# Zero matmuls ahead of the first data, a start loaded in smaller parts, and token loads some steps sooner

### What is the reference?

```python
for i in range(DEPTH):                        # DEPTH = 2
    q, k, v, mq, gate = split_proj(jnp.einsum('bld,de->ble', x, w_in[i]), SPLIT[i])
    o_mix = mixer(q, k, v)                    # A for layer 0, B for layer 1
    o_mem = memory_attention(mq, mem, w_mkv[i])
    y = concatenate([o_mix, o_mem]) * silu(gate)
    x = layer_norm(ALPHA * x + einsum('ble,ed->bld', y, w_out[i]), ln_g[i], ln_b[i])

def memory_attention(mq, mem, w_mkv):
    mk, mv = jnp.split(jnp.einsum('bmd,de->bme', mem, w_mkv), 2, axis=-1)
    ...
```

### Which lines change?

GpSimd fills an unused weight buffer with zeros at the start, and TensorE multiplies those zeros 17 times, waits for the first half piece's high part, and multiplies them 3 times more before its first real matmul; the results go to a bank that the first real matmul into it starts anew. The memory is loaded and split in six parts instead of five, the second weight piece in two halves like the first, and the order of the loads at the start is changed so that each half piece is followed by one memory part. The loads of the token chunks are issued zero to three steps sooner, and most of their splits zero to two steps sooner.

```diff
-MEM_PARTS = ((0, 1), (1, 2), (2, 4), (4, 6), (6, 8))
+MEM_PARTS = ((0, 1), (1, 2), (2, 3), (3, 4), (4, 6), (6, 8))
+IN_HALVES, MEM_FIRST = 2, 4
 X_STAGES, REST_STAGES = 12, 2
-X_LOADS = (2, 4, 6, 8, 10, 12, 14, 15, 16, 17, 18, 19, 20, 21, 22, 23)
-X_STEPS = (9, 11, 13, 15, 17, 19, 21, 22, 20, 21, 22, 23, 24, 24, 25, 25)
+X_LOADS = (2, 3, 5, 7, 8, 10, 11, 12, 13, 14, 15, 16, 17, 18, 19, 20)
+X_STEPS = (8, 10, 12, 14, 16, 18, 19, 20, 20, 21, 21, 22, 22, 23, 24, 25)
 X_STEPS = tuple(max(X_STEPS[:i + 1]) for i in range(len(X_STEPS)))
 REST_AT, REST_EVERY = 30, 3
 CONSTANTS_AT, SPILL_AT = 36, 44
...
-        first_in, first_hi, first_lo = sem("first_in"), sem("first_hi"), sem("first_lo")
+        half_in = [sem(f"half_in{i}") for i in range(IN_HALVES)]
+        half_hi, half_lo = sem("half_hi"), sem("half_lo")
+        spare_zeroed = sem("spare_zeroed")
...
                 nc.sync.dma_start(y_dram[a], gate[a % 2]).then_inc(y_stored[a % 2], 16)
-            nc.sync.dma_start(raw[:, 0, 0:HALF], weights[0, :, 0:HALF]).then_inc(first_in, 16)
-            for i in range(len(MEM_PARTS)):
+            def load_memory(i):
                 nc.sync.dma_start(mem_raw[:, mem_part(i)], mem_cols[:, mem_part(i)]).then_inc(mem_in[i], 16)
-                if i == 0:
-                    nc.sync.dma_start(raw[:, 0, HALF:D], weights[0, :, HALF:D]).then_inc(raw_in[0], 16)
-                if i in (2, 3):
-                    load_piece(i - 1)
+
+            def load_first_half(n):
+                nc.sync.dma_start(raw[:, n, 0:HALF], weights[n, :, 0:HALF]).then_inc(half_in[n], 16)
+
+            def load_second_half(n):
+                nc.sync.dma_start(raw[:, n, HALF:D], weights[n, :, HALF:D]).then_inc(raw_in[n], 16)
+
+            for n in range(IN_HALVES):
+                load_first_half(n)
+                load_memory(2 * n)
+                load_second_half(n)
+                load_memory(2 * n + 1)
+            load_piece(2)
+            load_memory(4)
+            load_memory(5)
             nc.sync.dma_start(ident[:, :], identity).then_inc(ident_in, 16)
             for n in range(AHEAD):
                 load_piece(RAW + n)
...
         @block.gpsimd
         def _(pool):
+            nc.gpsimd.memset(w_spare[:, 1, 0:MEM].bitcast(F32), 0.0).then_inc(spare_zeroed, 1)
             nc.gpsimd.memset(a_zero, 0.0).then_inc(zeroed, 1)
             nc.gpsimd.memset(power[:, 0:1], -0.5).then_inc(zeroed, 1)
             pool.wait_ge(zeroed, 2)
...
                                              v_stage[:, first:first + size], ident[:, :])
                 mm.then_inc(t_ready, 1)
+            def zeros_multiplied(n):
+                zeros = w_spare[:, 1, 0:MEM]
+                for _ in range(n):
+                    nc.tensor.matmul(TB[0][:, 0:MEM], zeros[:, 0:P], zeros, start=True, stop=True)
+
+            def before_the_first():
+                pe.wait_ge(spare_zeroed, 1)
+                zeros_multiplied(17)
+                pe.wait_ge(half_hi, 1)
+                zeros_multiplied(3)
+
             def first_layer_steps():
+                before_the_first()
                 for T in range(A_STEPS):
                     for U, unit in enumerate(UNITS_A):
                         if unit.first <= T < unit.first + 2:
...
                 layer, k = divmod(step, KC)
                 n = step // 2
-                if step == 0:
-                    pe.wait_ge(first_lo, 1)
+                if step % 2 == 0 and n < IN_HALVES:
+                    pe.wait_ge(half_lo, n + 1)
                 else:
                     pe.wait_ge(w_lo, n + 1)
                 part = [first for first, _ in MEM_PARTS]
...
         @block.scalar
         def _(act):
-            def first_weights():
-                act.wait_ge(first_in, 16)
-                nc.scalar.copy(w_of(0)[:, 0, 0:HALF], raw[:, 0, 0:HALF]).then_inc(first_hi, 1)
+            def weight_half_high(n):
+                act.wait_ge(half_in[n], 16)
+                nc.scalar.copy(w_of(n)[:, 0, 0:HALF], raw[:, n, 0:HALF]).then_inc(half_hi, 1)
             def weight_high(n):
                 if n >= PIECES:
                     return
-                cols = slice(HALF if n == 0 else 0, D)
+                cols = slice(HALF if n < IN_HALVES else 0, D)
                 act.wait_ge(raw_in[raw_slot(n)], 16 * raw_count[n])
                 if n == FIRST_MEM:
...
                 nc.scalar.copy(sparse_out, OB[0][:, SPARSE:2 * SPARSE]).then_inc(sparse_low, 1)
             def first_layer_steps():
-                first_weights()
-                memory_high(0)
-                weight_high(0)
-                memory_high(1)
-                memory_high(2)
-                weight_high(1)
-                memory_high(3)
+                for n in range(IN_HALVES):
+                    weight_half_high(n)
+                    memory_high(2 * n)
+                    weight_high(n)
+                    memory_high(2 * n + 1)
                 for T in range(A_STEPS):
                     for key in events.get(("A", T - 1), ()):
                         if key[0] != "fill":
...
                         memory_values_high(T - MEM_AT)
                     for n in splits.get(("A", T), ()):
                         weight_high(n)
-                    if T == 0:
-                        memory_high(4)
+                    if MEM_FIRST + T < len(MEM_PARTS):
+                        memory_high(MEM_FIRST + T)
                     due = tile_at(T, LAG_EXP)
                     if due is not None:
                         exponential(*due)
...
             def weight_low(n):
                 if n >= PIECES:
                     return
-                cols = slice(HALF if n == 0 else 0, D)
+                cols = slice(HALF if n < IN_HALVES else 0, D)
                 dve.wait_ge(w_hi, n + 1)
                 if n == FIRST_COLUMNS:
                     dve.wait_ge(pv_done, PV_A)
...
                     times_gate(cols.start, n, OB[half][:, 0:n]).then_inc(y_done, 1)
             def first_layer_steps():
-                dve.wait_ge(first_hi, 1)
-                less(w_of(0)[:, 1, 0:HALF], raw[:, 0, 0:HALF], w_of(0)[:, 0, 0:HALF]).then_inc(first_lo, 1)
-                memory_low(0)
-                weight_low(0)
-                memory_low(1)
-                memory_low(2)
-                weight_low(1)
-                memory_low(3)
+                for n in range(IN_HALVES):
+                    dve.wait_ge(half_hi, n + 1)
+                    less(w_of(n)[:, 1, 0:HALF], raw[:, n, 0:HALF], w_of(n)[:, 0, 0:HALF]).then_inc(half_lo, 1)
+                    memory_low(2 * n)
+                    weight_low(n)
+                    memory_low(2 * n + 1)
                 dve.wait_ge(zeroed, 2)
                 for T in range(A_STEPS):
                     due = tile_at(T, LAG_MASK)
...
                         memory_values_low(T - MEM_AT)
                     for n in splits.get(("A", T), ()):
                         weight_low(n)
-                    if T == 0:
-                        memory_low(4)
+                    if MEM_FIRST + T < len(MEM_PARTS):
+                        memory_low(MEM_FIRST + T)
                     due = at_step(T, "split", 0)
                     if due is not None:
                         split_low(*due, 0)
```

### Where does the old version spend its time?

One profiled execution on the slowest core, in us unless ns is written; L12 is line 12 of the kernel. 1 busy time (PEld: TensorE's weight loads), 2 busy tenths in 40 slices (PEclk: granted clock), 3 DMA queues, 4 the chain that ended last, 5 costly groups with the idle time before them and its releaser, 6 DMA issues.

```text
span 1016.5 us, 16340 instructions; the slowest of 8 cores (1009.2 to 1016.5 us)
## 1 busy us (share of the span) xinstructions
PE 994.3 (98%) x6058; PEld 920.8 (91%) x6058; DVE 693.0 (68%) x1626; ACT 464.1 (46%) x968; POOL 20.9 (2%) x30
## 2 busy tenths in 40 slices
PE   6989999999999999999999999999999999999997
PEld 6889989999999899999987777899999999999985
DVE  4656576777675667667864343977777787777787
ACT  4545444443444255335543111475455555455554
POOL 0000000000000000000000000200000000000000
PEclk9999999999999999999999999999999999999999
DMA  7944311111111111111444542464445544433353
GB/s 212 260 134 114 128 56 56 57 56 56 63 57 56 56 43 56 56 57 57 145 132 157 197 153 90 130 223 149 132 138 164 158 145 147 152 125 125 124 169 122
DMA packets 38894, 119.62 MB, mean 118 GB/s; under 512 B 4656, under 2 KB 9264, under 8 KB 38816
## 3 DMA queue, kind: packets, MB, share of 16 engines
q1 hardware_dynamic: 38816, 118.58, 37.1%
HBM read 108.34 MB, written 10.04 MB: 116 GB/s over the span
## 4 chain that ended last, share of the span: by engine, by line
PE 89%; DVE 4%; DMA 2%; ACT 2%; issue 2%; POOL 1%; SPq 0%; DVEq 0%; ACTq 0%
PE proj L1145 19%; PE proj L1147 18%; PE proj L1146 18%; PE out L1147 4%; PE out L1146 4%; PE out L1145 4%; PE scores L1145 4%; PE scores L1147 3%; PE scores L1146 3%; PE turn L1228 3%; DMA work<-x_cols 1%; PE out L1594 1%; DVE w_ops L1999 1%; PE out L1254 1%; PE turn L1553 1%
## 5 line engine op out<-in xcount | busy, mean ns | idle before, releaser
L1145 PE MATMUL proj<-ops,w_ops 128*128 128x344 f32 (+2 forms) x976 | 328.8, 337 | 12.1 <-DVE ops L1999 10.4
L1147 PE MATMUL proj<-ops,w_ops 128*128 128x344 f32 (+2 forms) x976 | 322.6, 331 | 0.0
L1146 PE MATMUL proj<-ops,w_ops 128*128 128x344 f32 (+2 forms) x976 | 321.7, 330 | 0.0
L1999 DVE SCALAR_TENSOR_TENSOR w_ops<-raw,w_ops 128x1024 fp32r<-128x1024 f32 (+1 forms) x130 | 157.4, 1214 | 112.7 <-ACT w_ops L1677 107.1
L1145 PEld LDWEIGHTS proj<-ops,w_ops 128*128 128x128 f32 x976 | 185.0, 190 | 19.4 <-DVE w_ops L1999 8.2
L1677 ACT CAST w_ops<-raw 128x1024 fp32r<-128x1024 f32 (+1 forms) x129 | 134.6, 1047 | 122.5 <-PE turn L1353 43.7
L1146 PEld LDWEIGHTS proj<-ops,w_ops 128*128 128x128 f32 x976 | 185.4, 190 | 5.3
L1147 PEld LDWEIGHTS proj<-ops,w_ops 128*128 128x128 f32 x976 | 184.9, 189 | 5.7
L1749 ACT CAST ops<-turn 128x448 fp32r<-128x448 f32 (+3 forms) x96 | 35.5, 383 | 89.9 <-PE turn L1228 89.6
L1770 ACT ACTIVATE work<-work,soft 128x385 f32<-128x385 f32 (+2 forms) x96 | 56.9, 592 | 34.3 <-DVE soft L2034 31.4
L2026 DVE COPY work<-sinks_neg 128x1 f32<-128x1 f32 (+1 forms) x72 | 10.7, 149 | 82.3 <-PE scores L1147 82.3
(11 more groups left out here) (296 smaller groups left out, 1944.1 us busy)
## 6 DMA issues: line engine op xcount, KB each, us to landing
raw<-weights SPq DMA_DIRECT2D x153, 512.0 KB, 3.9
work<-weights SPq DMA_DIRECT2D x14, 512.0 KB, 4.1
y_scratch<-work SPq DMA_DIRECT2D x16, 344.0 KB, 2.2
work<-x_cols SPq DMA_DIRECT2D x16, 172.0 KB, 5.3
stage<-y_scratch SPq DMA_DIRECT2D x8, 344.0 KB, 3.5
work<-y_scratch SPq DMA_DIRECT2D x8, 344.0 KB, 3.5
work<-x_rows SPq DMA_DIRECT2D x1, 2560.0 KB, 10.8
x_scratch<-work SPq DMA_DIRECT2D x5, 512.0 KB, 2.8
```

The lines of the kernel that those rows point to most:

```text
L1145: nc.tensor.matmul(dst, l[0], r[0], start=start, stop=False, **kw)
L1146: nc.tensor.matmul(dst, l[0], r[1], start=False, stop=False, **kw)
L1147: return nc.tensor.matmul(dst, l[1], r[0], start=False, stop=stop, **kw)
L1999: return nc.vector.scalar_tensor_tensor(out=dst, in0=a, scalar=1.0, in1=b, op0=ALU.mult, op1=op)
```

### How fast was the old version?

| | before |
|---|---|
| time, median of 3 runs (lowest to highest) | 1018.07 us (1016.89 to 1018.96) |
| the profiled execution's own time | 1018.41 us |
| its span, slowest core (all cores: 1009.2 to 1016.5) | 1016.5 us |
| TensorE matmuls, share of the span busy | 994.3 us, 98% |
| TensorE weight loads | 920.8 us, 91% |
| VectorE | 693.0 us, 68% |
| ScalarE | 464.1 us, 46% |
| the chain that ended last, TensorE's share | 89% |
| weight loads: 512 KB each, median from issue to landing | 3.9 us |
| token chunk loads: 172 KB each, median from issue to landing | 5.3 us |

### What happened to the run time?

Faster: a run takes 0.54% less time than it did.

The kernel after takes 1012.61 us (median) against 1017.83 us for the kernel before on the same chip; the ratio is 0.9946, 95% interval 0.993 to 0.9961, so 0.4 to 0.7% faster. Two of the six executions after (1136.08 and 1081.26 us) and one of the six before (1104.62 us) fell in a slower state; they count in the medians but not in the ratio.

The account below looks back on a forecast made before the run. TensorE, busy for 98% of the span, was taken to bound the kernel. The stall's end about 4 us earlier plus half the clock's 1.6 us made 4.8 us, rounded down a little: 1013.6 us, between 1010.5 and 1016.6 us.

Parts of the forecast that it names:

- The early gains reach the end: Whole kernel: TensorE hardly waits after the first 80 us, so a microsecond gained early reaches the end nearly whole.
- The token stall: Window 50 to 60 us, TensorE idle 3.2 us: last chunk load moves about 4 us sooner, some stall should remain.
- the clock's 1.6 us: The 20 us after the token stall, clock at 0.92: costs 1.6 us, of which half was expected to be saved.
- The start: First matmuls: zeros raising the clock earlier and part of a 1.4 us weight wait were to save 2.5 to 3.5 us.
- the term for the clock: From 14.40 to 18.8 us: 21 matmuls of 256 columns at the 1.2 GHz level cost 1.9 us too much.
- later waits for data: At the start, after the 6.0 us first wait: the other early waits should shrink, since smaller parts are split sooner.
- all four waits for split operands: Taken as waits of TensorE at the start, 10.4 us in all; the longest, 6.0 us for the first data, stays.
- The sum: Whole kernel: stall's end about 4 us earlier plus half of the clock's 1.6 us, 4.8 us less, rounded down a little.
- The way to slower: Token loads ahead of weight loads make weight pieces late, TensorE stalls half a load's 5 us: 1020.6 us, chance 0.06.

### Why was the prediction right in time and direction, and where its terms were off?

**Main cause.** Most of the gain comes from issuing the token chunks' loads sooner, which ends TensorE's wait for them: the first token unit (the 48 matmuls of the first token projection) takes 7.5 to 7.6 us on every core, where it took 8.4 to 11.3 us. With that list alone changed the kernel took 1013.91 us against 1018.06 us (ratio 0.9962, 0.995 to 0.9975); with all of the change 1012.61 us against 1017.83 us (0.9946, 0.993 to 0.9961). With the zeros and the smaller parts but the old token schedule it took 1016.23 us (0.9987 of before), with the zeros alone 1018.03 us (1.0005).

**The early gains reach the end: right.** The prediction took it that TensorE bounds the kernel after the first 80 us. The point where the first token unit ends moved from 59.6 to 55.2 us on the latest core, the clock behind it no longer fell (a mean of 0.92 over the next 20 us before, 1.00 after), and the slowest span shrank by 5.9 us.

**The token stall: right in mechanism, too small in size.** The prediction had the end of the stall 4 us sooner, because the last chunk's load moves three steps, and half of the clock's 1.6 us saved, and expected that some stall would remain because TensorE comes sooner and the bytes are the same. Nothing remained: TensorE is busy for 10.00 of the 10 us from 50 us on, and the clock stays at 1.00, so the whole 1.6 us was saved. The bytes, the same in both kernels, were not the limit; the order of the loads was. The last chunk's load moved by 7.4 us on the slowest cores, from 52.54 to 45.18 us, and not by the 4 us of three steps, as the kernel before had a loop there. It shows on its slowest core, first in SyncE's timeline (SPq is its issue), then in the chain of waits, then in TensorE's timeline (start us, us, what, and in brackets the idle time before it):

```profile
42.90 0.91 SPq L953 DMA_DIRECT2D work<-x_cols  x2
45.67 0.97 SPq L953 DMA_DIRECT2D work<-x_cols  x2
51.34 0.33 SPq L948 DMA_DIRECT2D raw<-weights  x1
51.72 1.83 SPq L953 DMA_DIRECT2D work<-x_cols  x2
...
42.90 5.71 DMA work<-x_cols
...
49.02 1.05 ACT w_ops L1677
50.09 1.23 DVE w_ops L1999
...
52.54 5.36 DMA work<-x_cols
...
56.70 0.42 PE L1145 MATMUL proj<-ops,w_ops 128*128 128x344 f32 x1 [1.65 <-DVE ops L1999]
...
59.01 0.42 PE L1145 MATMUL proj<-ops,w_ops 128*128 128x344 f32 x1 [1.57 <-DVE ops L1999]
```

ScalarE waited 2.7 us for a chunk whose load was issued at 42.90 us; the split of the next weight piece stood behind that wait (49.02 us), SyncE issued the next weight load only when VectorE had its half (51.34 us), and the last two chunks behind it, 6.05 us after the two before them, where earlier pairs were 2.85 us apart. TensorE then waited for those two, 1.65 and 1.57 us. After the change ScalarE still waits 2.01 us for a chunk on the slowest core, up to 46.77 us, but the last chunk's load has been issued by then (45.18 us): its split begins at 51.39 us, and TensorE comes to it at about 54.8 us. How such a loop grows was seen with the splits moved sooner and the loads left: ScalarE waited 16.4 us for chunks, the next weight piece was split behind that wait, SyncE issued the next loads only behind that split, and the kernel took 1023.84 us against 1018.06 us. The Trainium skill, on its page "DMA: Bandwidth & Descriptors", in the section "Anatomy of one DMA — SWDGE (gpsimd) path" (on transfers that GpSimd issues), says that a semaphore wait of a transfer is made on the issuing sequencer before dispatch; the trace agrees for SyncE's transfers, the chunk loads at 51.72 us standing behind the weight load that waited until 51.34 us.

**The start: this is the step that missed.** The prediction gave zeros and smaller parts 2.5 to 3.5 us, of which 1.9 us for the clock (21 matmuls of 256 columns at the 1.2 GHz level from 14.40 us on) and the rest for shorter waits. Layer 1's memory keys begin 1.2 us sooner in the mean of the cores and 1.1 us on the latest core. Without the new token schedule the start was worth 1.5 us of the time (1016.23 against 1017.71 us). What failed is the term for the clock: the zeros do bring it up (with the whole change the matmuls of the slowest core run at the 2.4 GHz level from 6.97 us on), but the data of the next steps comes when it comes. In the stretch that the term was for nothing was saved: 23 matmuls advance at the 1.2 GHz level from 15.0 to 20.4 us. The sooner clock saved time on the matmuls ahead of it: in all 28 real matmuls of the slowest core advance at that level, 45 before, which is 1.5 us by an estimate (17 x 0.09 us). Most of that went into the later waits for data, which were to shrink: on the slowest cores they grew in sum from 2.65 us (1.25 and 1.40) to 3.91 us (2.84 and 1.07), in the mean of the cores from 2.4 to 3.9 us. The prediction also took all four waits for split operands, 10.4 us, as waits at the start; two of them, 1.65 and 1.57 us, are the token stall at 56.70 and 59.01 us. With the zeros alone added to the kernel before, TensorE waited 2.32 and 3.69 us, began the third eighth of the keys' depth at 14.71 us (14.40 us before), and the matmuls fell back to the 1.2 GHz level within a microsecond. With the whole change but for the zero matmuls the kernel took 1012.37 us, not to be told from 1012.61 us. The Trainium skill, on its page "TensorE: Matmul & The Clock Gate", in the section "HAM oscillation — how this bites in real kernels", tells of a kernel whose waits for data throw its matmuls back to the lower level again and again; here it happened once, behind the waits of 2.32 and 3.69 us.

**The sum: near, in part by luck.** It took 4 us for the end of the stall, with the start in it, and 0.8 us for the clock; on the slowest core these were 4.3 and 1.6 us. 1013.6 us was forecast, 1012.61 us measured. But the 4 us was the way that the last load moves, and no load sets that point any more. The 4.3 us came about otherwise: the token projections begin 1.6 us sooner on the latest core, not some 3 us, and the first of them takes 7.5 us there without a wait, where the kernel before took 8.4 to 11.3 us. The start gave less than forecast and the stall more, and the two nearly cancel.

**The way to slower: it did not come.** Token loads ahead of weight loads were to make weight pieces late by 2.5 us. Something of the kind can be seen: five of the eight cores wait 1.2 to 1.7 us for split keys ahead of the memory values (step 16), where all had waited 0.4 to 0.5 us before. On core 4, whose keys of layer 1 begin at 21.7 us, ScalarE waits 4.11 us for the first chunk, and the chain runs from it through the weight pieces to that wait (start us, us, what):

```profile
19.10 4.96 DMA work<-x_cols
...
24.47 1.05 ACT w_ops L1703
...
26.80 5.07 DMA raw<-weights
...
34.21 0.34 DVE kv L2023
...
34.69 0.48 PE scores L1159
```

It is the same hold-up at an earlier place: the wait for a chunk delays the split of a weight piece, and with it a weight load. The wait is found on the five cores whose keys of layer 1 begin first, and the slowest core, which alone sets the time, has no such wait in this profile.

**What stays open.** Whether the last 0.2% between the sooner loads alone (0.9962) and the whole change (0.9946) comes from the smaller parts or the new split steps: the intervals overlap. The ratio of the zeros and smaller parts with the old token schedule (0.9987) times that of the new token schedule alone (0.9959) is 0.9946, that of the whole change, which fits a small gain of the smaller parts but is within the noise. The smaller parts without the zeros and without the token schedule were not run.

### What carries over to other kernels?

A load's lead over its use must be longer than its landing time at that point of the kernel, and where an in-order engine both consumes the load and frees the buffers for the next ones, a short lead feeds on itself. Look in the chain for a turn that repeats (load, split, issue, load) and break it by issuing the load sooner; consuming sooner made it worse here, by 5.8 us. Work that only brings TensorE's clock up gains nothing where waits for data follow it: the zeros alone left 1018.03 us against 1017.71 us.

### What was not expected of the hardware?

The token chunks are 172 KB and took a median of 5.3 us to land before and 6.3 us after, about as long as, and then longer than, weight pieces of three times the size in the same stretch (512 KB: 5.1 us before and 5.2 us after, from 14 to 64 us; over the whole kernel 3.9 and 4.0 us). The slower landing of the chunks left no wait of TensorE for them, as the loads were issued sooner.

In the first 20 us the column of the granted clock is no sure sign of the level: on the slowest core before it reads 1.00 from 10 to 15 us, while 256-column matmuls advance by 0.21 us. The spacing of the matmuls has to be read there.
